# First mixer's attention: values stationary, probabilities streamed

## The chip, the cores and the metric

The kernel runs on one core of a Trainium2 chip, and the other seven cores are not used. Its time is the device time of one launch, in microseconds. The core has a matrix engine (TensorE, PE in the profile), a vector engine (VectorE, DVE), an activation engine (ScalarE, ACT), GpSimd (POOL), and SyncE (SP), which issues most of the transfers. Sixteen DMA engines carry all transfers. Matrix products are written to eight PSUM banks of 128 partitions by 512 f32; everything else is in SBUF, 128 partitions wide.

## The reference

The program is two two-layer networks in a row on 256 tokens of width 1024. The change touches only the first layer's mixer of the first network, a windowed attention with a sink beside a gated token-mixing part:

```python
p = sink_softmax(concat([s_loc, s_ctx], -1), sink)       # s: 128 queries x (256 own keys + 256 context keys), per head
o = einsum('bhgqk,bkhd->bqhgd', p[..., :span], vn) + einsum('bhgqk,bkhd->bqhgd', p[..., span:], v_ctx)
y = concat([attn, mix], -1) @ w_out                      # attn: 512 wide (8 heads of 64), mix: 512 wide
x = x + g1 * y
```

There are eight query heads and two key/value heads (four query heads share one), and g1, like five other rows of the layer (shifts, scales, gates), is a product of the conditioning vector with a 1024x1024 block of `mod_w`.

## The kernel before

`first_block` holds the whole first mixer. Tokens come in two tiles T of 128. The input projection is seven blocks of 256 columns, the output projection four; each block of weights (1 MB) is split by ScalarE (`make_high`, a cast) and VectorE (`make_low`, a subtraction) into a high and a low half, and TensorE takes three products of them for f32 precision (L712, 48 passes a block). Weight blocks land in a ring of six slots, and a slot is loaded again when the block in it is done; here the probabilities of the attention lie in four of these slots, so that the first two blocks of the output projection can be loaded only when the first tile's heads are mixed (`mixed`), and the other two when all are.

The attention has 16 units: for each tile T, for c in 0 to 3, head c and head 4 + c. A unit is 128 queries by 512 keys:

- `score` (L758) on TensorE between the projections, then `mask` on VectorE (L961: scale, window, maximum), `shift`, and `exps` on ScalarE (L872, with the row's sum on the side), in place in the ring.
- `turn_probs` (L776) turns a unit's four 128x128 pieces by TensorE into a PSUM bank; a copy brings them back to SBUF (`PT`, four places), by VectorE for the eight units of T = 0 (L1092), by ScalarE for the eight of T = 1 (L917).
- `mix` (L786) takes the turned probabilities as the stationary operand, 128x128, and streams 64 columns of values: four products, eight passes in f32. The heads of a tile come out as 128 tokens by 512 columns in bank 4 + T.
- `scale` (L973 to L981) on VectorE divides the whole tile by the sums as it leaves PSUM, into `cat`.
- `turn_cat` (L794) turns `cat` into the layout that the output projection needs, four pieces at a time: `TURNS` 0 and 1 are the heads of the two tiles, 2 and 3 the gated half. `high_cat` (ScalarE, L882) and `low_cat` (VectorE, L1020) split what was turned.

TensorE's order is written out by hand (L806 to L853): turns run two units ahead of mixes, single products of `mod_w` chunks (`rows.multiply`, L276) stand between them, then `mix_tokens` (the gated half's token mixing, L801), the last turns, and the four blocks of the output projection. VectorE's order is L1046 to L1124. Two kinds of `mod_w` transfer run beside all this: chunks of 1 MB that TensorE multiplies (ring of two), and halves of 512 KB that VectorE accumulates (`rows.accumulate`, L312 and L315, ring of three). A transfer into a ring is issued by SyncE only when what was there before has been used: `fetch` waits for multiplies, `fetch_halves` for accumulates. SyncE's order is L634 to L683, and it issues strictly in it. After the output projection the program goes on with `experts`: its first transfers are twelve 1 MB chunks (`load_late`, L349), then 512 gathers of expert rows.

Of the kernel before, what the change touches and what calls it, by code (L numbers as in the profile page):

```python
# [576 lines left out]
def first_block(kit, dram, rows, vec, bias, shared, first_root):  # L577
# [10 lines left out]
    with contextlib.ExitStack() as stack:  # L588
# [38 lines left out]
        gi0 = gate_in.n  # L627
        squares, half_done = kit.count("squares_summed"), kit.count("last_block_half_done")
        last_of = lambda T: (bank(no - 1)[:, 0, :], kit.bank[4][:, 0:BLK])[T]

        with nc.Block() as block:
            @block.sync
            def _(sp):
# [52 lines left out]
            def _(pe):  # L686
# [19 lines left out]
                def product(b, out, between={}, ready=at_once, steps=every):  # L706
                    pe.wait_ge(split.sem, p0 + b + 1)
                    hi, lo = (a[b % 2].rearrange("p (k n) -> p k n", k=KD) for a in (w_hi, w_lo))
                    for T, k in steps:
                        ready(T, k)  # L710
                        for n, (w, t) in enumerate([(lo, x_hi), (hi, x_lo), (hi, x_hi)]):
                            mm = nc.tensor.matmul(out[:, T, :], t[:, k, T * P:(T + 1) * P], w[:, k, :],  # L712
                                                  start=(k == 0 and n == 0), stop=(k == KD - 1 and n == 2), skip_group_check=True)
# [53 lines left out]
                def turn_probs(j):  # L767
# [6 lines left out]
                    pe.wait_ge(exped.sem, x0 + j + j // HEADS + 1)  # L774
# [5 lines left out]
                def mix(j):  # L780
                    T, h = units[j]
                    wait_copied(j)
                    a = h // GQA * HD
                    for c in range(4):
                        values = proj[:, c, Q_W + KV_W + a:Q_W + KV_W + a + HD] if c < NT else kvc[:, c - NT, KV_W + a:KV_W + a + HD]
                        mm = nc.tensor.matmul(kit.bank[4 + T][:, h * HD:(h + 1) * HD], PT[:, j % 4, c, :], values,  # L786
                                              start=(c == 0), stop=(c == 3))
                    mixed.up(mm)

                def turn_cat(j):  # L790
                    T, k = TURNS[j]
                    pe.wait_ge(written.sem, w0 + {0: 1, 1: 2, 2: 4, 3: 4}[j])
# [44 lines left out]
                turn_cat(1)  # L837
# [3244 lines left out]
```

## Time and profile before

| what | value |
|---|---|
| time, median of 3 runs | 2685.62 us (2680.95 to 2693.99) |
| span of the profiled execution | 2685.7 us |
| TensorE busy | 2368.8 us, 88% |
| VectorE busy | 1851.2 us, 69% |
| ScalarE busy | 1218.2 us, 45% |
| data moved | 811.27 MB, mean 302 GB/s |

The page gives the span of the profiled execution, from its first to its last instruction, and no other time of it. Busy time counts a matrix pass from its start to its modelled end, and passes overlap, so the distance from start to start tells more than the duration of one. In a timeline a row is a run of like instructions of one engine: start, length, engine, line, operation, tiles, shapes and their number; in brackets stands the idle time before it and what ended that.

### The profile page before, as it was taken

To read this page: it belongs to the slowest core of one execution; us is meant where nothing else is said; L and a number is where in the kernel's file an instruction comes from. 1 tells how busy PE (TensorE), PEld (TensorE's weight loads), DVE (VectorE), ACT (ScalarE), POOL (GpSimd) and SP (SyncE) were. 2 spreads that over 40 slices of the span, in tenths; PEclk is the share of its full clock that TensorE was granted. 3 is DMA by queue.
4 is the path that set the end of the run, shared out by engine and by line. 5 is a ranking of instruction groups with operands and counts; after the bars stand their busy time and mean duration, and the time that the engine had idled before them with its cause. 6 is when DMAs were issued, how large, how long until landed. Compare 5 with 4: busy or idle time off the path is not lost. (4 is left out here: it accounts for less than half of the span.)

```text
span 2685.7 us, 35259 instructions
## 1 busy us (share of the span) xinstructions
PE 2368.8 (88%) x12931; PEld 1574.4 (59%) x12932; DVE 1851.2 (69%) x3447; ACT 1218.2 (45%) x2591; POOL 640.2 (24%) x547
## 2 busy tenths in 40 slices
PE   6988778888888988888778799999999998968999
PEld 4774333443334444343332278898888887856887
DVE  4768776678567776867765566675666666797665
ACT  3433434444445544444434454456445444445543
POOL 0003444453444444455544300000000000003000
PEclk9999999999999999999999999999999999988999
DMA  9799999999999999999999945542555554312553
GB/s 390 282 385 418 404 427 427 422 427 426 424 404 412 389 423 414 426 427 427 427 423 425 427 158 187 187 157 95 184 185 179 188 187 167 104 50 112 186 185 114
DMA packets 121706, 811.27 MB, mean 302 GB/s; under 512 B 15713, under 2 KB 18825, under 8 KB 26584
## 3 DMA queue, kind: packets, MB, share of 16 engines
q0 software_dynamic: 74160, 540.05, 48.2%
q1 hardware_dynamic: 47400, 269.32, 27.9%
q8 instruction: 85, 1.39, 0.2%
q14 instruction: 61, 0.50, 0.0%
HBM read 807.12 MB, written 1.15 MB: 301 GB/s over the span
## 5 line engine op out<-in xcount | busy, mean ns | idle before, releaser
L1451 PE MATMUL bank<-rows,diag 128*128 128x512 f32 (+1 forms) x2060 | 995.2, 620 | 216.3 <-ACT diag L1607 215.9
L1849 DVE CUSTOM_DVE_ANT_0 rows<-rows,h 128x1024 f32<-128x1024 f32 (+1 forms) x512 | 620.0, 1224 | 360.4 <-DMA rows<-in_peer_rows,idx 354.4
L1451 PEld LDWEIGHTS bank<-rows,diag 128*128 128x128 f32 (+1 forms) x2060 | 371.5, 194 | 743.0 <-ACT diag L1607 421.8
L1330 POOL DMA_INDIRECT rows<-in_peer_rows,idx x512 | 604.7, 1181 | 747.3 <-PE bank L1451 685.9
L1598 ACT ACTIVATE picks<-picks 128x1 f32<-128x1 f32 (+1 forms) x512 | 103.3, 202 | 638.9 <-DVE picks L1849 618.3
L2194 PE MATMUL bank<-hT_pair,halves 128*128 128x512 f32 x864 | 307.2, 398 | 0.4 <-DVE hT_pair L2072 0.4
L2195 PE MATMUL bank<-hT_pair,halves 128*128 128x256 f32 x864 | 242.2, 280 | 0.0
L1607 ACT ACTIVATE diag<-const_table,picks 128x128 f32<-128x128 f32 (+1 forms) x512 | 205.5, 401 | 48.0 <-ACT picks L1602 1.1
L2128 DVE TENSOR_TENSOR halves<-weight_ring,halves 128x2048 fp32r<-128x2048 f32 x73 | 167.0, 2288 | 72.3 <-ACT halves L2123 72.1
L2194 PEld LDWEIGHTS bank<-hT_pair,halves 128*128 128x128 f32 x864 | 162.3, 188 | 40.8 <-DVE hT_pair L2072 1.0
L1363 PE MATMUL bank<-halves_b,halves_a 128*128 128x256 f32 x912 | 171.5, 330 | 0.6 <-issue 0.6
L2195 PEld LDWEIGHTS bank<-hT_pair,halves 128*128 128x128 f32 x864 | 163.1, 189 | 0.8
L1602 ACT ACTIVATE picks<-picks 128x1 f32<-128x1 f32 (+1 forms) x512 | 150.7, 294 | 18.9 <-ACT picks L1598 0.4
L2123 ACT CAST halves<-weight_ring 128x2048 fp32r<-128x2048 f32 x73 | 139.4, 1911 | 42.9 <-PE bank L2203 27.0
L1363 PEld LDWEIGHTS bank<-halves_b,halves_a 128*128 128x128 f32 x912 | 124.3, 190 | 56.5 <-issue 56.5
L2128 DVE TENSOR_TENSOR halves_b<-weight_ring,halves_b 128x2048 fp32r<-128x2048 f32 x36 | 82.5, 2291 | 64.0 <-ACT halves_b L2123 64.0
L2194 PE MATMUL bank<-hT_pair,halves_b 128*128 128x512 f32 x336 | 119.4, 398 | 1.4 <-DVE work L2304 1.4
L3801 POOL MEMSET weight_ring<- 128x1024 f32 x1 | 1.0, 952 | 498.4 <-POOLq L3037 498.4
L2203 PE MATMUL bank<-halves_a,hidden 128*128 128x512 f32 x320 | 103.7, 395 | 0.0
L2128 DVE TENSOR_TENSOR halves_a<-weight_ring,halves_a 128x2048 fp32r<-128x2048 f32 x36 | 82.4, 2289 | 25.0 <-ACT halves_a L2123 25.0
L2123 ACT CAST halves_a<-weight_ring 128x2048 fp32r<-128x2048 f32 x36 | 68.9, 1914 | 59.3 <-PE bank L2203 57.4
L2195 PE MATMUL bank<-hT_pair,halves_b 128*128 128x256 f32 x336 | 94.2, 280 | 0.0
(592 smaller groups left out, 3761.8 us busy)
## 6 DMA issues: line engine op xcount, KB each, us to landing
weight_ring<-in_ffn_w_gate SPq DMA_DIRECT2D x44, 1024.0 KB, 5.0
weight_ring<-in_ffn_w_up SPq DMA_DIRECT2D x44, 1024.0 KB, 4.8
weight_ring<-in_ffn_w_down SPq DMA_DIRECT2D x44, 1024.0 KB, 4.8
mod_ring<-in_mod_w SPq DMA_DIRECT2D x16, 1024.0 KB, 8.8
weight_ring<-in_peer_w_q SPq DMA_DIRECT2D x16, 1024.0 KB, 9.5
half_ring<-in_mod_w SPq DMA_DIRECT2D x24, 512.0 KB, 6.9
rows<-in_mod_w SPq DMA_DIRECT2D x12, 1024.0 KB, 9.1
weight_ring<-in_attn_w_in SPq DMA_DIRECT2D x12, 1024.0 KB, 4.8
```

What stands on the lines that cost most here:

```text
L1330: nc.gpsimd.indirect_dma_start(ring[:, s], None, dram["peer_rows"], bass.IndirectOffsetOnAxis(ap=idx[:, T, n:n + 1], axis=0)).then_inc(row ...
L1363: mm = nc.tensor.matmul(kit.bank[hh % 2][:, half * SEQ:(half + 1) * SEQ], w[:, k, half * P:(half + 1) * P], t[:, :, k, :], start=(k == 0 a ...
L1451: mm = nc.tensor.matmul(bank[:, :], diag[0:n, j % DIAG_SLOTS], ring[0:n, j % ROW_SLOTS, D + half * 512:D + (half + 1) * 512], start=(j in ...
L1598: gelued.up(nc.scalar.activation(its_dot, its_dot, ACT.Gelu_apprx_tanh))
L1602: scaled.up(nc.scalar.activation(its_weight, its_dot, ACT.Copy, scale=its_gate))
L1607: weighed.up(nc.scalar.activation(diag[r, j % DIAG_SLOTS], eye[r], ACT.Copy, scale=its_weight))
L1849: dotted.up(nc.vector.tensor_tensor_reduce(out=ring[r, s, 0:D], in0=ring[r, s, 0:D], in1=its_h, scale=1.0, scalar=0.0, op0=ALU.mult, op1=A ...
L2123: self.kit.nc.scalar.copy(hi, w).then_inc(self.high_made.sem, 1)
L2128: self.kit.nc.vector.tensor_tensor(lo, w, hi.bitcast(F32), ALU.subtract).then_inc(self.split.sem, 1)
L2194: nc.tensor.matmul(bank[:, :], w_hi[:, k, cols], halves.pair[:, k, :], start=(k == 0), stop=False, skip_group_check=True)
L2195: mm = nc.tensor.matmul(bank[:, SEQ:2 * SEQ], w_lo[:, k, cols], halves.hi[:, k, :], start=False, stop=(k == KD - 1), skip_group_check=True)
L2203: mm = self.kit.nc.tensor.matmul(self.kit.bank[4 + 2 * T + half][:, :], hidden[:, f % 2, s, T * P:(T + 1) * P], w[:, s, half * 512:(half + ...
```

## The change

- `mix` now takes a pair of units (heads c and 4 + c of one tile). The values (128 keys by 64) are the stationary operand, and the turned probabilities (128 keys by 128 queries) are streamed. The two heads go to partitions 0 to 63 and 64 to 127 of bank 4 + T, so that the heads come out turned, as the projection wants them; the rows of `attn_out_w` are put in that order on the host. `turn_cat` of the heads, `scale` and its write to `cat` fall away: `high_cat` and `low_cat` read banks 4 and 5 directly.
- The division moves ahead of the turns: `factor` makes the reciprocals, then ScalarE scales the eight units of T = 0 in place (between emptying banks 5 and 6), and VectorE those of T = 1 (`even`, between its copies).
- ScalarE does the exponentials of T = 1 before the two gelus, and `make_high` of the first output block before its copies of the last two units.
- The first output block is taken in two halves, the heads of both tiles before `mix_tokens`, the gated parts at the end.
- SyncE issues the first two output blocks before the store of row (0, 5) and three chunk loads together; the last three half loads go behind the last output blocks. On VectorE, of the six accumulates of the last halves, which stood 3, 1, 1 and 1, three now stand ahead of each of the first two gated sums.

```diff
@@ sync
-                rows.store(sp, (0, 5))
-                rows.fetch(sp, 1)
-                rows.fetch_halves(sp, 3)
                 sp.wait_ge(mixed.sem, mi0 + HEADS)
                 W.issue(sp, b0 + nb + 2)
-                rows.fetch(sp, 2)
+                rows.store(sp, (0, 5))
+                rows.fetch(sp, 3)
                 sp.wait_ge(mixed.sem, mi0 + len(units))
                 W.issue(sp, b0 + nb + no)
+                rows.fetch_halves(sp, 3)
@@ tensor
-                    pe.wait_ge(exped.sem, x0 + j + j // HEADS + 1)
+                    if j < HEADS:
+                        pe.wait_ge(evened.sem, ev0 + j + 1)
+                    else:
+                        pe.wait_ge(evened_dve.sem, ed0 + j - HEADS + 1)
...
-                def mix(j):
-                    T, h = units[j]
-                    wait_copied(j)
-                    a = h // GQA * HD
-                    for c in range(4):
-                        values = proj[:, c, Q_W + KV_W + a:Q_W + KV_W + a + HD] if c < NT else kvc[:, c - NT, KV_W + a:KV_W + a + HD]
-                        mm = nc.tensor.matmul(kit.bank[4 + T][:, h * HD:(h + 1) * HD], PT[:, j % 4, c, :], values,
-                                              start=(c == 0), stop=(c == 3))
-                    mixed.up(mm)
+                def mix(pair):
+                    T, c = pair // GQA, pair % GQA
+                    wait_copied(2 * pair)
+                    wait_copied(2 * pair + 1)
+                    for s in range(4):
+                        for v in range(2):
+                            a = v * HD
+                            values = proj[:, s, Q_W + KV_W + a:Q_W + KV_W + a + HD] if s < NT else kvc[:, s - NT, KV_W + a:KV_W + a + HD]
+                            mm = nc.tensor.matmul(kit.bank[4 + T][a:a + HD, c * P:(c + 1) * P], values, PT[:, (2 * pair + v) % 4, s, :],
+                                                  start=(s == 0), stop=(s == 3), skip_group_check=True)
+                            if s == 3:
+                                mixed.up(mm)
...
-                for j in range(len(units)):
+                for j in range(0, len(units), 2):
                     if j + 2 < len(units):
                         turn_probs(j + 2)
-                    mix(j)
-                    if j in (3, 9, 12):
+                        turn_probs(j + 3)
+                    mix(j // 2)
+                    if j in (4, 8, 12):
                         rows.multiply(pe, 1)
-                    if j == HEADS + 3:
-                        turn_cat(0)
...
+                first_half = [(T, k) for T in range(NT) for k in range(4)]
+                product(nb, bank(0), ready=ready, steps=first_half, starts=((0, 0),))
                 mix_tokens()
-                turn_cat(1)
-                wait_copied(2 * HEADS - 1)
-                product(nb, bank(0), ready=ready, steps=every[:4])
+                rows.multiply(pe, 1)
                 turn_cat(2)
                 turn_cat(3)
-                rows.multiply(pe, 2)
-                product(nb, bank(0), ready=ready, steps=every[4:]).then_inc(W.multiplied, 1)
+                rows.multiply(pe, 1)
+                product(nb, bank(0), ready=ready, steps=[(T, k + 4) for T, k in first_half], starts=()).then_inc(W.multiplied, 1)
@@ scalar
                 empty(5)
+                for u in range(HEADS):
+                    if u == 0:
+                        act.wait_ge(factored.sem, f0 + 1)
+                    evened.up(nc.scalar.activation(probs(u), probs(u), ACT.Copy, scale=soft[:, 7, u:u + 1]))
+                exps(1, 0, 2)
                 empty(6)
+                exps(1, 2, HEADS)
                 act.wait_ge(emptied.sem, emptied_at(6))
                 for a in (v0, u0):
                     gelued.up(nc.scalar.activation(proj[:, :, a:a + A_W], proj[:, :, a:a + A_W], ACT.Gelu_apprx_tanh))
-                exps(1)
                 for j in range(HEADS, 2 * HEADS):
...
-                    if j == HEADS + 4:
+                    if j == HEADS + 3:
                         high_cat(0)
                     if j == HEADS + 5:
+                        make_high(nb)
+                    if j == HEADS + 6:
                         kit.roots(act, [(stat[:, 3], stat[:, 2])])
-                    if j == HEADS + 6:
-                        make_high(nb)
@@ vector
+                def even(u):
+                    dve.wait_ge(factored.sem, f0 + 2)
+                    evened_dve.up(nc.vector.tensor_scalar(probs(u), probs(u), soft[:, 7, u:u + 1], None, ALU.mult))
...
                 mask(11)
+                factor(0)
                 rows.accumulate(dve, 2)
...
                 for j in range(HEADS):
+                    if j == 3:
+                        factor(1)
                     dve.wait_ge(probs_turned.sem, pt0 + j + 1)
...
-                rows.accumulate(dve, 3)
-                scale(0)
+                    for u in {3: (0,), 4: (1,), 5: (2,), 6: (3,), 7: (4, 5, 6, 7)}.get(j, ()):
+                        even(HEADS + u)
                 normal = norm_values()
                 next(normal)
-                rows.accumulate(dve, 1)
                 low_cat(0)
+                make_low(nb)
                 next(normal)
-                make_low(nb)
-                scale(1)
+                low_cat(1)
                 join(0)
                 join(1)
                 rows.add(dve, 4)
-                for j in range(1, 4):
-                    low_cat(j)
+                low_cat(2)
+                low_cat(3)
                 make_low(nb + 1)
                 for j in range(no):
                     if j < 2:
-                        rows.accumulate(dve, 1)
+                        rows.accumulate(dve, 3)
```

## Rows read from the trace of the kernel before

**Rows 1.** The page: span and instructions.
```profile
span 2685.7 us, 35259 instructions
```
**Rows 2.** Busy us (instructions) by stretch; then TensorE's granted clock, DMA share, GB/s.
```profile
132.00:150.00 18.00, 17.15 (x177) 14.38 (x177) 15.81 (x28) 9.21 (x12) 0.00 (x0) 1.00 0.97 383
150.00:176.00 26.00, 23.81 (x218) 22.38 (x217) 19.16 (x19) 7.31 (x7) 0.02 (x1) 1.00 0.95 386
```
**Rows 3.** Timeline of TensorE from 121 to 179 us: start, length, what.
```profile
121.31 0.61 PE L786 MATMUL bank<-kvc,vectors 128*128 128x64 f32 x4
...
122.59 0.61 PE L786 MATMUL bank<-kvc,vectors 128*128 128x64 f32 x4
123.13 1.07 PE L276 MATMUL bank<-mod_ring,c_wide 128*32 128x256 f32 x16
124.13 0.65 PE L776 MATMUL bank<-const_table,weight_ring 128*128 128x128 f32 x4
...
142.59 1.11 PE L801 MATMUL bank<-proj,ws 128*128 128x128 f32 x8
...
153.89 0.28 PE L712 MATMUL bank<-halves_b,x_high 128*128 128x256 f32 x1
...
165.50 1.93 PE L276 MATMUL bank<-mod_ring,c_wide 128*32 128x256 f32 x32
...
167.80 0.38 PE L700 MATMUL bank<-halves_b,x_high 128*128 128x256 f32 x1
...
178.82 1.97 PE L1345 MATMUL bank<-const_table,h 128*128 128x128 f32 x8 [5.01 <-DVE h L1805]
```
**Rows 4.** Timeline of VectorE from 115 to 175 us.
```profile
115.04 0.75 DVE L312 TENSOR_SCALAR hT<-half_ring,c_wide 128x1024 f32<-128x1024 f32 x1 [1.35 <-DMA half_ring<-in_mod_w]
116.31 1.28 DVE L315 SCALAR_TENSOR_TENSOR hT<-half_ring,c_wide,hT 128x1024 f32<-128x1024 f32 x1 [0.51 <-DMA half_ring<-in_mod_w]
117.51 1.88 DVE L1092 COPY vectors<-bank 128x512 f32<-128x512 f32 x3
...
141.14 2.29 DVE L936 TENSOR_TENSOR halves_a<-weight_ring,halves_a 128x2048 fp32r<-128x2048 f32 x1 [0.67 <-ACT halves_a L863]
...
174.50 0.42 DVE L1042 TENSOR_TENSOR x_res<-x_res,kvc 128x256 f32<-128x256 f32 x1
```
**Rows 5.** Line L2565: durations in ns (least, median, most), first and last start, forms.
```profile
L2565 PEld LDWEIGHTS bank<-weight_ring,stick_values x16: 133/137/137, 1857.5 to 1858.7; 128*64 128x64 f32 x16
L2565 PE MATMUL bank<-weight_ring,stick_values x16: 272/326/430, 1857.5 to 1858.8; 128*64 128x256 f32 x8, 128*64 128x128 f32 x8
```
**Rows 6.** Timeline of ScalarE from 127 to 142 us.
```profile
127.39 0.59 ACT L917 COPY vectors<-bank 128x512 f32<-128x512 f32 x1 [1.89 <-PE bank L776]
...
139.21 1.90 ACT L863 CAST halves_a<-weight_ring 128x2048 fp32r<-128x2048 f32 x1
```
**Rows 7.** Timeline of SyncE's issues from 124 to 175 us.
```profile
124.26 0.32 SPq L371 DMA_DIRECT2D mod_ring<-in_mod_w  x1
128.02 3.10 SPq L376 DMA_DIRECT2D half_ring<-in_mod_w  x3
131.25 0.82 SPq L214 DMA_DIRECT2D weight_ring<-in_attn_out_w  x2
...
142.79 0.80 SPq L214 DMA_DIRECT2D weight_ring<-in_attn_out_w  x2
...
148.75 1.20 SPq L371 DMA_DIRECT2D mod_ring<-in_mod_w  x2
149.99 24.18 SPq L214 DMA_DIRECT2D weight_ring<-in_peer_w_q  x6
```
**Rows 8.** DMA issued at 178.93: its size and us to landing.
```profile
rows<-in_mod_w SPq DMA_DIRECT2D x1, 1024.0 KB, 4.8
```
**Rows 9.** Stretches behind the block, columns as in rows 2.
```profile
178.00:182.00 4.00, 2.50 (x11) 2.10 (x12) 3.93 (x6) 1.17 (x2) 0.07 (x1) 0.50 0.60 192
...
186.00:190.00 4.00, 3.69 (x31) 2.43 (x32) 0.00 (x0) 0.00 (x0) 0.00 (x0) 0.74 1.01 428
```

More of the change, by code:

```diff
@@ L627, in first_block @@
         gi0 = gate_in.n
+        factored, evened = kit.count("best_exped_probs_factored"), kit.count("gates_ready_probs_scaled")
+        evened_dve = kit.count("halves_ranked_probs_scaled")
+        f0, ev0, ed0 = factored.n, evened.n, evened_dve.n
         squares, half_done = kit.count("squares_summed"), kit.count("last_block_half_done")
@@ L704, in last_product, with product @@
                     mm.then_inc(W.multiplied, 1)
-                def product(b, out, between={}, ready=at_once, steps=every):
+                def product(b, out, between={}, ready=at_once, steps=every, starts=((0, 0), (1, 0))):
                     pe.wait_ge(split.sem, p0 + b + 1)
@@ L712, in product @@
                             mm = nc.tensor.matmul(out[:, T, :], t[:, k, T * P:(T + 1) * P], w[:, k, :],
-                                                  start=(k == 0 and n == 0), stop=(k == KD - 1 and n == 2), skip_group_check=True)
+                                                  start=((T, k) in starts and n == 0), stop=(k == KD - 1 and n == 2), skip_group_check=True)
                         if (T, k) in between:
@@ L867, in empty, with exps @@
                     emptied.up(nc.scalar.copy(proj[:, :, IN_ORDER[b] * BLK:(IN_ORDER[b] + 1) * BLK], bank(b)))
-                def exps(T):
+                def exps(T, a=0, b=HEADS):
                     act.wait_ge(shifted.sem, n0 + 2 * T + 2)
-                    for u in range(T * HEADS, (T + 1) * HEADS):
+                    for u in range(T * HEADS + a, T * HEADS + b):
                         exped.up(nc.scalar.activation(probs(u), probs(u), ACT.Exp, bias=soft[:, 2, u:u + 1], accum_out=soft[:, 4, u:u + 1]))
-                    exped.up(nc.scalar.activation(soft_of(5, T), soft_of(3, T), ACT.Exp))
+                    if b == HEADS:
+                        exped.up(nc.scalar.activation(soft_of(5, T), soft_of(3, T), ACT.Exp))
                 def turn_out(dst, n, src):
@@ L880, in high_cat @@
                     T, k = TURNS[j]
-                    act.wait_ge(turned.sem, t0 + 6 + j)
+                    if j < 2:
+                        act.wait_ge(mixed.sem, mi0 + HEADS * (j + 1))
+                    else:
+                        act.wait_ge(turned.sem, t0 + 4 + j)
                     cat_high.up(nc.scalar.copy(x_hi[:, k:k + 4, T * P:(T + 1) * P],
@@ L971, in shift, with factor @@
                     shifted.up(nc.vector.tensor_scalar(soft_of(2, T), soft_of(1, T), -1.0, None, ALU.mult))
-                def scale(T):
+                def factor(T):
                     dve.wait_ge(exped.sem, x0 + (HEADS + 1) * (T + 1))
                     kit.dve(nc.vector.tensor_tensor(soft_of(6, T), soft_of(5, T), soft_of(4, T), ALU.add))
-                    kit.dve(nc.vector.reciprocal(soft_of(7, T), soft_of(6, T)))
-                    dve.wait_ge(mixed.sem, mi0 + HEADS * (T + 1))
-                    by_pair = lambda a: a.rearrange("p (v c d) -> p c v d", v=2, d=HD)
-                    written.up(nc.vector.tensor_tensor(
-                        by_pair(cat[:, T, 0:Q_W]), by_pair(kit.bank[4 + T][:, :]),
-                        soft_of(7, T).rearrange("p (c v) -> p c v", v=2).unsqueeze(3).to_broadcast([P, GQA, 2, HD]), ALU.mult))
+                    factored.up(nc.vector.reciprocal(soft_of(7, T), soft_of(6, T)))
+                def even(u):
+                    dve.wait_ge(factored.sem, f0 + 2)
+                    evened_dve.up(nc.vector.tensor_scalar(probs(u), probs(u), soft[:, 7, u:u + 1], None, ALU.mult))
                 def norm_values():
@@ L1186, in experts @@
          "loaded", "squares_summed", "tile_normed", "turned", "turned_high", "turned_out_dve", "block_high_made",
-         "block_split", "head_queried", "bank_emptied", "keys_scored", "key_scores_copied", "halves_ranked", "best_shifted",
-         "best_exped", "experts_chosen", "gates_ready", "row_dotted", "dot_gelued", "dot_scaled", "row_weighed", "row_summed"))
+         "block_split", "head_queried", "bank_emptied", "keys_scored", "key_scores_copied", "halves_ranked_probs_scaled", "best_shifted",
+         "best_exped_probs_factored", "experts_chosen", "gates_ready_probs_scaled", "row_dotted", "dot_gelued", "dot_scaled", "row_weighed", "row_summed"))
     keys_in, tables_in, late_in, edge_moved = (kit.count(n) for n in (
@@ L4034 @@
         elif name in BLOCKED:
+            if name == "attn_out_w":
+                heads = a[..., :Q_W, :].reshape(2, GQA, HD, D).swapaxes(0, 1).reshape(a.shape[:-2] + (Q_W, D))
+                a = _np.concatenate([heads, a[..., Q_W:, :]], -2)
             a = a.reshape(a.shape[:-2] + (KD, P, a.shape[-1] // BLK, BLK))
```

2 lines of the change are left out of this document (1 added, 1 removed).

## The prediction

> **What bounds the kernel now.** I read the page first, then the busy times by stretch, then TensorE's, VectorE's, ScalarE's and SyncE's rows of the attention in order of time. The span is 2685.7 us [rows 1]; the three runs have their median at 2685.62, and the page gives no time around the span, so the sum below is made against 2685.7. The change lies between 96 and 178 us. There TensorE is busy nearly throughout, and so are the DMA engines: 0.97 and 0.95 of the time from 132 to 176 us, at 383 and 386 GB/s [rows 2]. Two things run close together: TensorE's order of work, and SyncE's queue, which feeds it. After this block the kernel loads 12 MB of late rows and then gathers expert rows through the same DMA engines, in series with the block: what the block's end gains or loses, the kernel's end gains or loses.
>
> In the attention TensorE sets the pace: a head costs a turn (4 passes) and a mix (8 passes), 1.28 us from one head's last four passes to the next one's, 0.107 a pass. The mixes end at 142.6, the first block of the output projection at 153.9 [rows 3], and the last gated sum at 174.9 [rows 4].
>
> **The change part by part.**
>
> *Mix.* The passes stay 16 for a pair of heads, but each loads 64 columns of values and streams 128 columns of probabilities, for the two column halves of the array in turn. The nearest row is the f32 product at L2565: stationary 128x64, eight passes of 256 and eight of 128 columns, into alternating halves; its 16 starts lie within 1.3 us [rows 5], 0.087 us apart, 0.058 at 128 columns. So 16 passes cost 0.93 us. Upper bound: today's 0.107 a pass, 1.71. I take 0.93, from the row of the same shape. Entering and leaving a tiled product costs more: around the modulation multiply (L276) the next starts come 0.54 and 1.00 us on, where 0.43 (four passes) and 0.86 (32 such passes take 1.93, 16 take 1.07) are due [rows 3]: 0.25 a round trip, bounds 0 and 0.4. A pair is then 0.86 (turns) + 0.93 + 0.25 = 2.04 us, against 2.56: over eight pairs 4.2 us less. Two turns of finished heads leave TensorE: 8 passes, 0.9 us.
>
> *Division.* ScalarE's eight scalings of the first tile cost at most 0.59 each (a copy of that size [rows 6]), 4.7 us; they lie between ScalarE's fifth and sixth emptying of a projection bank, where it now waits for TensorE: nothing. Without that cover the first turns would wait for them. VectorE's eight of the second tile cost about 0.4 each (half of the 0.75 of a 128x1024 scaling [rows 4]), between its copies; with two copies (1.88 for three [rows 4]) a pair takes it 2.05 us, just TensorE's pace. Its first copy still starts at 117.5, since the accumulates ahead of it wait for DMA [rows 4]. The first mix waits for two copies instead of one, 0.6 us. One activation table load is saved, off the path.
>
> *Attention on TensorE.* Walked through: first mix 118.85; the first tile's four mixes done at 127.0; then 2.04 a pair and 1.0 a multiply. SyncE may issue the first two projection blocks once the first tile is mixed, at 127.1 instead of 131.25 [rows 7]. A lone 1 MB transfer lands 4.8 us after its issue [rows 8], queued ones follow at 2.45 us (1.05 MB at 428 GB/s [rows 9]): blocks at 131.9 and 134.4, and behind them, at 136.9, the modulation chunk that the last multiply inside the loop needs. Before, that chunk was issued at 124.26, ahead of the blocks [rows 7]. TensorE comes to this multiply at about 134 and waits 2.9 us; the last mix is done at 139.1 instead of 142.6: 3.5 gained of 5.1. ScalarE's cast of the first block (1.90 us [rows 6]), now ahead of its last two copies, waits for that landing at 131.9 and hides in the same wait.
>
> *To the end of the first projection block.* Finished heads come straight from PSUM: their cast (0.6), subtraction (0.7) and hand-overs hide behind the first tile's four steps (1.45 us); the second tile's steps 1.45, token mixing 1.95, a multiply 1.0, 0.3 of waiting for the join with the gates, two turns 0.9, a multiply 1.0, eight steps 2.9, and 0.1: 11.1 us, as today's 11.3 (142.6 to 153.9). End 150.2, 3.6 us early.
>
> *What is late next.* Two moves bite. (1) The gate half's casts now end only 2.5 us before that end, so the split of the second block (1.90 on ScalarE, 2.29 on VectorE [rows 4, 6]) is ready at 151.2: 1.0 us gone. (2) Of six accumulates at 1.28 us [rows 4], four stood ahead of this point and one ahead of each of two gated sums; now three stand ahead of each. The first three run 151.2 to 155.05, the gated sum to 156.5, the split of the third block to 158.75: the third product starts at 158.85, though the second ended at 157.05. It ends at 164.6, only 0.8 us ahead of today's 165.4.
>
> The same accumulates hold SyncE. Its last three half loads stood ahead of the projection blocks (128.02 [rows 7]) and now stand behind them all; each waits until the half that used its slot is accumulated: 152.5, 153.75, 155.05. Queued behind them on SyncE are four row loads (today between the blocks of 142.79 and the chunks of 148.75), a row store, the last two modulation chunks, and the query weights (today from 149.99 [rows 7]). The DMA engines, which worked through this time, have nothing from about 148, when the last projection blocks land, to 152.5. From there in order: halves landed by 158.8 (half a transfer sooner after their issue than 4.8), four row loads by 164.4 (0.52 MB at 386 GB/s [rows 2], 1.4 each), the chunks at 166.9 and 169.3, the first query block at 171.8. TensorE, free at 164.6, waits 2.3 us, multiplies 1.0, waits 1.4, multiplies 1.0, reduces 0.6 and runs the last product, 5.85: 176.8, against 173.65 (167.80 [rows 3] and as much). The cast and split of the query block are done at 177.1, the last sum at 178.0 against 174.9: 3.1 late. The query weights fill the queue until 184.0, so the first late rows land at 186.5 instead of 183.7 (178.93 and 4.8 [rows 8]): nothing more is lost there.
>
> **Sum:** 2685.7 - 3.6 (to 150.2) + 1.0 + 1.8 (second and third product) + 3.7 (two waits for chunks) + 0.3 (hand-overs at them) = 2688.9, rounded to 2689.
>
> A rule of the Trainium skill speaks against the mix: "TensorE: Matmul & The Clock Gate", Part 3 (what overlaps and what doesn't), has a weight load run beside a matmul only where the two use different row groups, and both halves of this mix use all rows. L2565's rows disagree: loads of 137 ns, starts 87 ns apart [rows 5]. By the rule the sum would be the second rival's 2697, by the rows 2689.
>
> **Rivals.** *The gain survives* (0.28). If the chunks come in time or the accumulates run earlier, the 3.6 us at 150.2 stay: 2682; with the splits' 2.8 still lost, 2685. For it: VectorE is busy only 19.2 of 26 us from 150 [rows 2], so there is room. Against it: its order is fixed, the first accumulate stands behind the split of the second block, and an accumulate must precede each half load.
>
> *Loads don't overlap* (0.08; slower than before). If a half's 8 passes pay load and stream, 0.137 + 0.109 each, a mix is 1.97 and a pair 3.1 us, 0.52 over today. After eight pairs the last mix ends at 147, 8 us behind the forecast, and all behind it moves along: 2697. It decides from 2.56 a pair on. Rows 5 speak against it.
>
> *The clock falls* (0.08). After 173.6 TensorE idles for 5.0 us [rows 3], and the granted clock is then 0.50 [rows 9], the lower level of 1.2 GHz. The new waits (2.3 and 1.4 us) stand just ahead of the last product; if they did the same, its 5.85 us would double: 2695. Against it: they are shorter, and the clock is 1.00 from 132 to 176 [rows 2].
>
> *The division doesn't do what it says* (0.04): ScalarE's scalings late, the first turns waiting for them; at most 4.7 us more, 2694.
>
> **Numbers.** The forecast has 0.52, its own range is 2685 to 2693. Every case alone lies within 13.4 us, the 0.5% that is about what a measurement of this kernel can tell from no change: same 0.93. Slower 0.04 takes two of the slow cases together, faster 0.03 a first rival with more than is seen here. The range goes from 2679 (the first rival, no switching cost, 2 us less, and a microsecond off the wait at 134) to 2697 (the second).
>
> **What would show it.** Right: the last mix near 139; turns of a pair 2.04 us after the pair before, plus multiplies; TensorE waiting for a modulation chunk near 134 and again ahead of the reduction; half loads issued after 152; DMA idle around 150. Wrong: pairs at 2.6 or more; no wait for chunks; the last gated sum before 174.

## The result, and the profile after

| what | before | after |
|---|---|---|
| time, median | 2690.02 us (7 runs, 2680.95 to 2693.99) | 2699.26 us (7 runs, 2693.18 to 2704.01) |
| span of the profiled execution | 2685.7 us | 2702.2 us |
| the block: from the modulation multiplication ahead of the reduction (L276; the reduction is L297) to the end of the last gated sum | 60.6 us | 68.4 us |

The ratio is 1.0036, with an interval of 1.0024 to 1.0049: 6.5 to 13.2 us slower, which lies within the 0.5% that was given 0.93. The forecast was 3.3 us slower, 2689.0; the measured median lies 2.3 us above the end of the range. Of the 10.3 us between forecast and median, 4.3 are the base: the sum starts from 2685.7, the span of the profiled execution, and the median of the seven runs of before is 2690.02. (A time is some 1.8 us above its span: the profiled execution of after has 2704.01 and 2702.2.) The other 5.9 are the step itself: 9.2 us instead of 3.3. Either error alone would have left the median inside the range.

Ahead of the change the programs are the same, and the profiled execution of after is already 1.15 us later there (a modulation multiplication at 94.61 instead of 93.46); at the reduction it is still 1.14 (116.36 instead of 115.22). To compare a time below with one of the forecast, take 1.14 off. The two profiled executions end 16.5 us apart; beyond the block single executions of like programs differ by several us, so the reading stays with the block and the first gathers behind it.

TensorE in the attention and up to the last product, kernel after:

```profile
125.72 1.09 PE L781 MATMUL bank<-const_table,weight_ring 128*128 128x128 f32 x8
126.74 0.66 PE L793 MATMUL bank<-vectors,proj 128*64 128x128 f32 x8
127.23 0.61 PE L793 MATMUL bank<-vectors,kvc 128*64 128x128 f32 x8
127.77 1.09 PE L781 MATMUL bank<-const_table,weight_ring 128*128 128x128 f32 x8
...
137.74 1.07 PE L276 MATMUL bank<-mod_ring,c_wide 128*32 128x256 f32 x16 [2.76 <-DMA mod_ring<-in_mod_w]
...
139.77 0.39 PE L714 MATMUL bank<-halves_a,x_high 128*128 128x256 f32 x1
...
146.54 1.07 PE L276 MATMUL bank<-mod_ring,c_wide 128*32 128x256 f32 x16 [1.78 <-DVE mod_line L326]
...
161.22 0.36 PE L714 MATMUL bank<-halves_a,x_high 128*128 128x256 f32 x1 [1.72 <-DVE halves_a L953]
...
171.48 1.93 PE L276 MATMUL bank<-mod_ring,c_wide 128*32 128x256 f32 x16 [4.28 <-DMA mod_ring<-in_mod_w]
173.94 1.93 PE L276 MATMUL bank<-mod_ring,c_wide 128*32 128x256 f32 x16 [0.52 <-DMA mod_ring<-in_mod_w]
175.64 1.08 PE L297 MATMUL bank<-hT,ones 128*32 128x256 f32 x8
```

A pair of heads takes 2.05 us from turns to turns (125.72 to 127.77), and the mixes are done at 139.77 instead of 142.6 [rows 3]: the attention is faster. Four waits stand out. Those of 2.76 us and of 1.72 (ahead of the third product, where 1.8 were put down) were forecast; one, of 1.78, was not; and one, forecast at 2.3, is 4.28 and leaves slow passes behind it: 16 of them take 1.93 us, the reduction 1.08. Where before these came at full clock without a wait, they took 1.93 for 32 [rows 3].

VectorE from the join with the gates on, kernel after:

```profile
143.91 2.16 DVE L1026 SCALAR_TENSOR_TENSOR h<-bank,bs,proj 128x128 f32<-128x128 f32 x8 [2.69 <-PE bank L809]
145.99 0.41 DVE L326 TENSOR_TENSOR mod_line<-mod_line,bank 128x256 f32<-128x256 f32 x1
...
151.15 2.29 DVE L953 TENSOR_TENSOR halves_b<-weight_ring,halves_b 128x2048 fp32r<-128x2048 f32 x1 [1.00 <-ACT halves_b L871]
153.35 4.06 DVE L315 SCALAR_TENSOR_TENSOR hT<-half_ring,c_wide,hT 128x1024 f32<-128x1024 f32 x3
...
183.46 0.42 DVE L1058 TENSOR_TENSOR x_res<-x_res,kvc 128x256 f32<-128x256 f32 x1
```

The add of a modulation line (L326) stands behind the eight operations of the join (L1026), and the multiplication at 146.54 waits for it. The accumulates (L315) run at 153.35, behind the split of the second block. SyncE's last half loads wait for them; its issues, the landing times of those loads, and the stretches, kernel after (columns as in [rows 7] and [rows 2]):

```profile
129.29 9.91 SPq L371 DMA_DIRECT2D mod_ring<-in_mod_w  x3
139.90 1.07 SPq L214 DMA_DIRECT2D weight_ring<-in_attn_out_w  x2
154.66 3.11 SPq L376 DMA_DIRECT2D half_ring<-in_mod_w  x3
...
160.75 1.09 SPq L371 DMA_DIRECT2D mod_ring<-in_mod_w  x2
161.89 21.24 SPq L214 DMA_DIRECT2D weight_ring<-in_peer_w_q  x6
...
188.88 3.53 SPq L349 DMA_DIRECT2D rows<-in_mod_w  x7
```

```profile
L376 SPq DMA_DIRECT2D half_ring<-in_mod_w x3: 328/328/328, 154.7 to 157.4; - x3
...
DMA to landing us min/median/max: 3.6/5.8/6.0
```

```profile
150.00:154.00 4.00, 3.30 (x28) 3.10 (x27) 3.00 (x3) 2.23 (x2) 0.00 (x0) 1.00 0.02 4
154.00:158.00 4.00, 4.00 (x35) 4.00 (x35) 3.79 (x4) 0.79 (x1) 0.00 (x0) 1.00 0.49 143
158.00:162.00 4.00, 2.28 (x19) 2.11 (x18) 3.93 (x4) 1.90 (x1) 0.00 (x0) 1.00 0.91 271
...
166.00:170.00 4.00, 1.21 (x11) 1.00 (x9) 3.93 (x4) 0.00 (x0) 0.00 (x0) 1.00 1.03 428
170.00:174.00 4.00, 2.00 (x20) 0.66 (x24) 0.03 (x1) 0.00 (x0) 0.00 (x0) 0.51 1.02 430
```

SyncE issues nothing from 140.97 to 154.66, and from 150 to 154 the DMA engines move 4 GB/s. They are then behind: at 166 to 174 they run at 430 GB/s, and TensorE is busy 3.21 of 8 us, waiting for the chunks that were issued at 160.75. Its granted clock falls to 0.51, about the lower of its two levels (1.2 GHz). So the reader sees where the gain of the attention goes: into a hole in the transfers around 150 that is paid for at 167.

### The profile page after: what moved, and what is told of

It is laid out like the page before. It is cut to its first block and busy times, and to the rows that moved or that the text cites. A ratio compares the mean times of both kernels' runs of the same rounds, so it can differ in the third digit from the quotient of the medians.

```text
span 2702.2 us, 35262 instructions
## 1 busy us (share of the span) xinstructions
PE 2372.0 (88%) x12923; PEld 1570.5 (58%) x12924; DVE 1853.5 (69%) x3453; ACT 1221.6 (45%) x2598; POOL 642.2 (24%) x547
## 3 DMA queue, kind: packets, MB, share of 16 engines
q8 instruction: 85, 1.39, 0.2%
HBM read 807.12 MB, written 1.15 MB: 299 GB/s over the span
## 5 line engine op out<-in xcount | busy, mean ns | idle before, releaser
L2141 ACT CAST halves_a<-weight_ring 128x2048 fp32r<-128x2048 f32 x36 | 68.9, 1914 | 59.8 <-PE bank L2221 57.9
```

Source lines behind the costliest of these rows:

```text
L2141: self.kit.nc.scalar.copy(hi, w).then_inc(self.high_made.sem, 1)
```

## The experiments

In all of them the block is counted as above, and the first gather from the start of the reduction (before: 91.6 us, after: 100.05). Each was timed beside runs of the kernel before on its own chip (medians 2689.6, 2689.3 and 2689.9).

**Only the move of the half loads, in the kernel before.** The attention stays as it was.

```diff
@@ sync, kernel before
                 rows.store(sp, (0, 5))
                 rows.fetch(sp, 1)
-                rows.fetch_halves(sp, 3)
                 ...
                 W.issue(sp, b0 + nb + no)
+                rows.fetch_halves(sp, 3)
@@ vector
-                rows.accumulate(dve, 3)
                 scale(0)
                 ...
-                rows.accumulate(dve, 1)
                 low_cat(0)
                 ...
                     if j < 2:
-                        rows.accumulate(dve, 1)
+                        rows.accumulate(dve, 3)
```

> Kernel before, with only the half loads and accumulates moved as in the changed kernel: SyncE's last three half loads behind the last output blocks, VectorE's six accumulates three and three ahead of the first two gated sums. Queue theory: SyncE stands still from 143 to about 154, TensorE waits for modulation chunks ahead of the last product, block 67 to 70 us instead of 60.6, time 1.003 of before. Rival (the streamed mix costs it): block stays at 60 to 61, time 1.000. Second rival (VectorE's accumulates delay the third product, SyncE's order does nothing): block 62 to 63.

Measured: 2698.85 us, ratio 1.0039 (1.0026 to 1.0053); block 69.1, first gather 102.3. TensorE and SyncE of this kernel:

```profile
172.14 1.94 PE L276 MATMUL bank<-mod_ring,c_wide 128*32 128x256 f32 x16 [4.11 <-DMA mod_ring<-in_mod_w]
174.61 1.94 PE L276 MATMUL bank<-mod_ring,c_wide 128*32 128x256 f32 x16 [0.54 <-DMA mod_ring<-in_mod_w]
```

```profile
155.50 3.11 SPq L376 DMA_DIRECT2D half_ring<-in_mod_w  x3
```

The move alone makes the same two waits, the same slow passes and the whole loss of time. The block of this execution holds 1.0 us that isn't the move's: the clock fell earlier as well (0.83 and 0.74 from 140 to 148 us), and the second half of the first output block starts 35.3 us after the reduction, 34.3 in the kernel before.

**The reverse: the change, with the half loads spread out again.** One accumulate at a time on VectorE, ahead of the split of the first output block and behind it, and the half loads among the other issues.

```diff
@@ sync, kernel after
-                rows.fetch(sp, 3)
+                rows.fetch(sp, 2)
+                rows.fetch_halves(sp, 1)
+                rows.fetch(sp, 1)
                 ...
-                rows.fetch_halves(sp, 3)
+                rows.fetch_halves(sp, 2)
@@ vector
                 low_cat(0)
+                rows.accumulate(dve, 1)
                 make_low(nb)
                 next(normal)
+                rows.accumulate(dve, 1)
                 low_cat(1)
+                rows.accumulate(dve, 1)
                 ...
                 rows.add(dve, 4)
+                rows.accumulate(dve, 1)
                 ...
-                        rows.accumulate(dve, 3)
+                        rows.accumulate(dve, 1)
```

> Changed kernel, but the last six accumulates of gate halves are put into VectorE's idle gaps (one behind each low half of the heads, one behind the token-normalisation, one behind the join, one ahead of each of the first two gated sums), and SyncE issues their three half loads among the chunk loads and behind the output blocks as the accumulates allow. Measure beside the time: the block's length from the reduction ahead of the attention (L297, 114.3 in the kernel before, 115.5 in the changed one) to the end of the last gated sum; it is 60.6 us before and 68.4 changed. Queue theory (SyncE is held by the late accumulates, so the last two modulation chunks and the query weights come late): no wait of TensorE for chunks ahead of the last product, block 58.5 to 60.5, time 0.998 to 1.000 of before. Rival (the streamed mix and its new order cost the time themselves): block stays near 68, time 1.0036 of before.

Measured: 2687.80 us, 0.9996 (0.9987 to 1.0006); block 60.5, first gather 90.8. TensorE no longer waits ahead of the reduction, and the clock holds there:

```profile
138.41 1.32 PE L276 MATMUL bank<-mod_ring,c_wide 128*32 128x256 f32 x16 [2.66 <-DMA mod_ring<-in_mod_w]
...
167.33 1.93 PE L276 MATMUL bank<-mod_ring,c_wide 128*32 128x256 f32 x32
169.08 0.61 PE L297 MATMUL bank<-hT,ones 128*32 128x256 f32 x8
```

With the loads in time the change loses nothing, but its own gain isn't there either: TensorE still waits 2.66 us for the chunk at 138 and 1.78 for VectorE's add. Part of it this execution lost to the clock: it fell behind the wait at 138 (0.52 from 139 to 141 us), and the second half of the first output block starts 34.7 us after the reduction instead of 33.3 in the kernel after. So some 1.4 of the 60.5 us are this execution's, not the program's.

**The change, with the two chunks issued ahead of the half loads.**

```diff
                 W.issue(sp, b0 + nb + no)
+                rows.fetch(sp, 2)
                 rows.fetch_halves(sp, 3)
```

> Changed kernel with one move on SyncE: the last two modulation chunks are issued ahead of the three half loads; VectorE's accumulates stay late. Queue theory: the chunk waits ahead of the last product are gone, and the block then ends by the query block's landing and the splits, near 61 to 63 us (68.4 changed). If VectorE's late accumulates are the cause: third product and all behind it as in the changed kernel, block 67 to 68.

Measured: 2695.12 us, 1.0020 (1.0008 to 1.0032); block 61.6, first gather 98.1. The chunks' waits are gone and 6.8 of the 7.8 us of the block are back, but the time gets back only some 4. SyncE of this kernel, its issues and then its waits from 170 to 190 us (total, times, longest):

```profile
155.29 3.10 SPq L376 DMA_DIRECT2D half_ring<-in_mod_w  x3
...
176.47 1.02 SPq L390 DMA_DIRECT2D mod_rows<-mod_line  x2
...
185.18 0.80 SPq L349 DMA_DIRECT2D rows<-in_mod_w  x2
```

```profile
SPq L349 <- DMA mod_rows<-mod_line: 6.6, 1, 6.6
```

The same wait in the kernel before:

```profile
SPq L349 <- DMA mod_rows<-mod_line: 2.6, 1, 2.6
```

The late rows (L349) wait 6.6 us for two row stores of 4 KB issued at 176.47. The half loads, still late, have pushed the six query blocks back, and the small stores stand behind these in the queue: the last query block lands 9.0 us after its issue, 5.0 in the kernel before. In this execution a delay of the transfers is thus carried past the block even where TensorE has caught up. The size is uncertain: in the profiles of the versions with the half loads spread this wait is 2.5 to 4.0 us.

**The spread half loads and the add ahead of the join.**

```diff
@@ vector, beside the edit of the spread half loads
                 low_cat(1)
+                rows.add(dve, 4)
                 ...
                 join(1)
-                rows.add(dve, 4)
```

> As the kernel with the accumulates spread, and VectorE adds the third product row (the add that TensorE's multiply behind the token mixing waits for) ahead of the join instead of behind it. Queue theory with that wait as a term of its own: TensorE's 1.8 us wait at this multiply is gone, the first output block ends about 1 us sooner, and the block is 57.5 to 59.5 us, 0.997 to 0.999 of before. If the wait at the multiply was covered by the join anyway: no difference from the spread kernel.

Measured: 2685.79 us, 0.9990 (0.9980 to 1.0000); block 57.9, 2.7 shorter than before, but first gather 91.65, as before. TensorE of this kernel:

```profile
146.39 1.07 PE L276 MATMUL bank<-mod_ring,c_wide 128*32 128x256 f32 x16
147.82 1.09 PE L804 MATMUL bank<-const_table,h 128*128 128x128 f32 x8 [0.36 <-DVE h L1028]
...
189.15 7.76 PE L1387 MATMUL bank<-halves_b,halves_a 128*128 128x256 f32 x48
```

The same query product in the kernel before:

```profile
188.17 6.02 PE L1363 MATMUL bank<-halves_b,halves_a 128*128 128x256 f32 x48
```

The wait of 1.78 is gone, 0.36 is left. Of the 2.6 us between this block and the one without the early add, about half is the add; the rest is the clock, which did not fall behind the wait at 139 in this execution. What is gained at the block's end is given back in this one profile by the first query product, whose 48 passes take 7.76 us here and 6.02 in the kernel before, and by a late row that comes 1.1 us later behind the block.

**The add alone, in the kernel after.** The same move of `rows.add(dve, 4)`, nothing else; it ran once.

> The changed kernel with VectorE's add of the modulation line ahead of the join instead of behind it, and nothing else. Theory (that wait of 1.78 us delays the first projection block, hence the accumulates, hence the last half loads and all that is queued behind them): the first block ends 1.1 us earlier, the half loads are issued and the two chunks land 1.0 us earlier against the reduction, and the block falls from 68.4 to 67.4 us. Rival (the half loads are late for their own sake, and the wait is hidden by them): the half loads are issued as before and the block stays at 68.4.

Measured: 2702.99 us (one run); block 69.2, half loads 38.1 us after the reduction instead of 38.3. The wait is gone, but the block did not shrink. TensorE of this kernel:

```profile
137.67 1.40 PE L276 MATMUL bank<-mod_ring,c_wide 128*32 128x256 f32 x16 [2.54 <-DMA mod_ring<-in_mod_w]
...
171.26 1.07 PE L276 MATMUL bank<-mod_ring,c_wide 128*32 128x256 f32 x16 [4.09 <-DMA mod_ring<-in_mod_w]
173.74 1.94 PE L276 MATMUL bank<-mod_ring,c_wide 128*32 128x256 f32 x16 [1.40 <-DMA mod_ring<-in_mod_w]
```

In this execution the clock fell already behind the wait at 137.67, which cost the mixes what the add gave; the first block's second half starts 0.2 us earlier instead of 1.1, and the half loads are issued 0.2 earlier with it. That they follow the first block holds: in the four versions with this order of VectorE (after, chunks first, this one and the next) they are issued 4.96 or 4.97 us after its second half starts, whether that is 33.2 or 34.7 us after the reduction. The size of the term is better seen between runs in which the clock did not fall there: with the spread half loads and the add ahead of the join (the run before this one) the second half of the first block starts 32.05 us after the reduction, with the chunks ahead (no such edit) 33.40 and in the kernel after 33.33, so about 1.3 us. These runs differ in the half loads too.

**The change, with TensorE kept busy in the long wait.** Twenty idle passes ahead of the last two chunks.

```diff
                     if j == 2:
+                        kit.keep_clock(kit.bank[5], 20)
                         rows.multiply(pe, 2)
                         rows.reduce(pe, 2)
```

> The changed kernel, with 20 passes of idle matmul (512 columns, constants into a free bank) on TensorE where it waits 4.3 us for the next-to-last modulation chunk. Theory (the wait halves the clock, and that is one of the three parts of the miss): the two multiplications behind the wait take 1.07 us each instead of 1.93, the reduction 0.61 instead of 1.08, the wait between the two multiplications grows to 1.4 us, the last product starts 1.3 us earlier, and the block from the multiplication ahead of the reduction to the last gated sum is 67.1 us instead of 68.4; the time falls by about 1 us, 2698. Rival (they are slow because the DMA engines write beside them): still 1.93, 1.93 and 1.08, block 68.4.

Measured: 2701.32 us, 1.0041 (1.0027 to 1.0055); block 68.5. TensorE of this kernel:

```profile
137.37 1.93 PE L276 MATMUL bank<-mod_ring,c_wide 128*32 128x256 f32 x16 [2.62 <-DMA mod_ring<-in_mod_w]
...
168.16 4.49 PE L183 MATMUL bank<-const_table 128*128 128x512 bf16 x20
172.77 1.07 PE L276 MATMUL bank<-mod_ring,c_wide 128*32 128x256 f32 x16
175.21 1.07 PE L276 MATMUL bank<-mod_ring,c_wide 128*32 128x256 f32 x16 [1.37 <-DMA mod_ring<-in_mod_w]
176.10 0.61 PE L297 MATMUL bank<-hT,ones 128*32 128x256 f32 x8
```

The slow passes are the clock's: with the engine busy they take 1.07 and 0.61 in this execution. From the issue of the half loads to the last product it is 20.9 us here and 22.0 in the kernel after, so 1.1 us of the miss. The block is no shorter because this execution lost 1.35 us ahead of the half loads, where its clock fell at 137.37, as in the run above. The time shows no gain.

**The rest of the 2.7 us.** Five versions of the spread half loads with the early add, each with one or two more edits: idle passes in the 5 us that TensorE waits behind the block (22) and in the next wait (8); the first two late rows multiplied behind the first query product; both, without the 8; and the chunk of 138 issued ahead of the first two output blocks, alone and with the late rows moved.

```diff
@@ tensor (experts), idle passes
+            kit.keep_clock(kit.bank[5], 22)
             for j, (T, k) in enumerate(jobs):
                 ...
+            kit.keep_clock(kit.bank[5], 8)
             late_rows(0, 2)
@@ tensor (experts), late rows behind the product
-            late_rows(0, 2)
             ...
             query(0, 0, 1)
             score(0)
-            late_rows(2, late)
+            late_rows(0, late)
@@ sync (first_block), chunk ahead of the output blocks
+                rows.fetch(sp, 1)
                 sp.wait_ge(mixed.sem, mi0 + HEADS)
                 W.issue(sp, b0 + nb + 2)
                 rows.store(sp, (0, 5))
-                rows.fetch(sp, 2)
+                rows.fetch(sp, 1)
```

> The best version so far (half loads between the accumulates, VectorE's add ahead of the join), with idle matmuls on TensorE in the 5.0 us ahead of the normed input's turns (22 passes) and in the wait for the first late row (8 passes). Its block is 2.7 us shorter than that of the kernel before, yet its first gather came no earlier against the reduction. Theory A (the clock: after the 5 us idle it stays at 0.50 until 192.6, in the kernel before until 188, and the query product takes 7.76 instead of 6.02 us): product at 5.8 to 6.0, first gather 2.5 us earlier, at 89 us after the reduction, time 2783 less 100, 2683. Theory B (the DMA engines' backlog: the late rows land no sooner): the product is shorter, but the first gather stays within 0.5 us of 91.65, time 2685.8.

> The best version so far, with the first two late rows multiplied behind the first query product instead of ahead of it. Theory A (the path to the gathers goes through TensorE's order: wait for a late row, two multiplications, product): the product starts at 185 instead of 189, the first gather comes 3 to 4 us earlier, about 88 us after the reduction, time about 2682; the product runs at half clock for longer. Theory B (the DMA backlog sets the gathers): the product is earlier but the first gather within 0.5 us of 91.65, time 2685.8.

> The two edits together: idle matmuls in the 5 us ahead of the normed input's turns, and the first two late rows multiplied behind the first query product. Theory A: product from about 183.5 at full clock, 5.9 us, first gather 5 to 6 us earlier, about 86 us after the reduction, time about 2680. Theory B: first gather within 0.5 us of 91.65, time 2685.8.

> The best version so far (half loads between the accumulates, VectorE's add ahead of the join), with the modulation chunk that TensorE waits 2.6 us for inside the mixes issued by SyncE ahead of the first two projection blocks instead of behind them. Theory (SyncE's order is all there is to that wait): the chunk is issued when its slot comes free, about 11 us after the reduction, 3.5 us sooner; the wait of 2.63 us goes, the block from the multiplication ahead of the reduction to the last gated sum falls from 57.9 to about 55.3 us; the time from 2685.8 to between 2683.5 and 2685.8, as what follows the block gives back some of it. Rival (the blocks then come 2.4 us later, and ScalarE's cast of the first one holds up its last copies): the wait moves to the turns or mixes behind it and the block stays within 0.5 us of 57.9.

> As the run before, and the first two late rows multiplied behind the first query product. Theory: block 55.3 us and the first gather about 85 us after the reduction (87.3 with the late rows' move alone, 91.65 without both); time about 2684. Rival (what is gained ahead of the gathers is lost within the gathers): time 2686 to 2688, as with the late rows' move alone.

| version | block | first gather | time, median | ratio to before |
|---|---|---|---|---|
| idle passes | 59.2 | 89.2 | 2693.00 | 1.0013 (1.0002 to 1.0024) |
| late rows behind | 57.8 | 87.3 | 2687.86 | 0.9990 (0.9980 to 1.0000) |
| both | 59.4 | 88.4 | 2693.85 | 1.0012 (1.0003 to 1.0021) |
| chunk ahead of the blocks | 59.0 | 89.4 | 2687.32 | 0.9996 (0.9985 to 1.0006) |
| chunk ahead and late rows behind | 58.75 | 89.1 | 2685.22 | 0.9984 (0.9975 to 0.9993) |

The query product with the idle passes, and with the chunk ahead of the blocks, which has none:

```profile
187.04 6.01 PE L1389 MATMUL bank<-halves_b,halves_a 128*128 128x256 f32 x48
```

```profile
187.89 6.01 PE L1388 MATMUL bank<-halves_b,halves_a 128*128 128x256 f32 x48
```

With idle passes the product takes 6.01 us and the first gather comes 2.4 us earlier, as the clock theory has it; but 6.01 is reached without them too, and with both edits the product takes 7.48, so that the idle passes set its time is not shown. With the late rows moved the first gather comes 4.3 earlier. So it is not the DMA engines alone that hold the gathers. But the time does not follow: both versions with idle passes are slower than before, and where they lose it these profiles don't show; from the start of the last gather to the end single executions differ by 7 us (1148 to 1155). About a us of the longer blocks with idle passes is the clock behind the wait at 138 again (1.80 and 1.93 us for sixteen passes, 1.07 with the late rows moved alone).

The chunk ahead of the blocks went the rival's way: its wait is gone and another stands in its place. The block is even 1.1 us longer than without this edit.

```profile
135.72 1.07 PE L276 MATMUL bank<-mod_ring,c_wide 128*32 128x256 f32 x16
139.34 0.86 PE L796 MATMUL bank<-vectors,proj 128*64 128x128 f32 x8 [2.55 <-ACT vectors L937]
```

ScalarE's cast of the first output block stands ahead of its last two copies and waits for the block, which now comes behind the chunk. The last version has the lowest ratio and is the only one whose interval lies wholly below before: 4.3 us (1.9 to 6.7), some 14 below the change as it was made. It overlaps the intervals of two others (the early add, the late rows behind), so that it is the best of them is not shown. Its time is near the 2684 expected, but by luck: block and first gather are 3.5 and 4.1 us longer than the expectation had them.

## Why the prediction was right or wrong

- **Mix: right.** 2.05 us a pair against 2.04 forecast, and the last mix at 138.6 (139.77 less 1.14) against 139.1. The rival that loads don't overlap is out: 3.1 us a pair was its price. The rule of the Trainium skill behind it ("TensorE: Matmul & The Clock Gate", Part 3) is not borne out for this shape.
- **Division: right.** ScalarE's eight scalings take 5.01 us, a little over the 4.7 put down as the most, and hide: the kernel after is 1.15 us late ahead of them and 1.14 at the reduction behind them. This is their row in the kernel after:

```profile
106.62 5.01 ACT L924 ACTIVATE weight_ring<-weight_ring,soft 128x512 f32<-128x512 f32 x8
```

- **"TensorE comes to this multiply at about 134 and waits 2.9 us": right,** 2.76.
- **"A multiply 1.0" inside the end of the first block: a wait was missed.** The chunk there is the first of a new line, and its multiplication waits for VectorE's add, which stands behind the join: 1.78 us, where 0.3 were put down for the join. The first block ends at 151.5 instead of 150.2, and with it the first half load is issued 1.0 us later than forecast (153.5 instead of 152.5). The runs with an undisturbed clock put this wait at about 1.3 us.
- **"Halves landed by 158.8 (half a transfer sooner after their issue than 4.8)": the step that failed.** 3.6 us was taken from a lone 1 MB load. The first half does land 3.6 us after its issue, the other two take 6.0 and 5.8, and the last lands at 162.1 (163.25 less 1.14): 3.3 late, of which 1.0 is the issue of the first and 2.3 what comes behind it (0.2 because the loads follow 1.39 us apart instead of 1.28, 2.1 the landing). What stands behind it went as forecast: the first chunk lands 8.2 us after the halves (8.1 forecast). The right price stood in the trace of the kernel before, where the three half loads of 128.02 [rows 7] are issued just as close together:

```profile
L376 SPq DMA_DIRECT2D half_ring<-in_mod_w x3: 327/328/386, 128.0 to 130.8; - x3
DMA to landing us min/median/max: 3.6/5.6/5.7
```

So the landing does not come from the hole in the transfers. Why the second and third half need close to 6 us, while the engines move 143 GB/s, was not tried and stays open.
- **"The clock falls", held as a rival at 0.08: partly true.** It fell in the wait of 4.28 us, not for the last product but for the two multiplications and the reduction ahead of it: 1.1 us.
- **The sum.** The term for the two waits for chunks was 3.7 us, and the block was to be 3.1 longer; it is 7.8 longer. Of the 4.7 missing, 1.0 comes from the missed wait, 2.3 from the halves' landing (with the 0.2 of their spacing), 1.1 from the clock, 0.3 from the rest. The first two are worked out from the rows of the two kernels; the third was seen in one execution with TensorE kept busy. The step was missed by 5.9 us, so 1.2 lie behind the block, where the prediction had "nothing more is lost": 0.6 up to the first gather (8.4 us later against the reduction, the block 7.8 longer), the other 0.6 not traced.
- **"What the block's end gains or loses, the kernel's end gains or loses": true of the loss, not of a gain.** With the chunks first the block got 6.8 us back and the time some 4; with the spread half loads and the early add the block ends 2.7 us sooner than before and the first gather comes no sooner.
- **"The gain survives" (0.28), and "the accumulates run earlier, the 3.6 us at 150.2 stay": half true.** With the accumulates spread and the add moved the block is 2.7 us shorter, and the time 2685.79 instead of 2689.6 (ratio 0.9990, interval up to 1.0000).
- **The mechanism** that the queue of half loads, not the attention, decides, was right and is shown from both sides: the move alone costs 9 us, taking it back removes the loss.

## What to carry to other kernels

When transfers are moved behind work that waits, follow the engine's order to the operation that frees their slot, and then what is queued behind them: a hole in the transfers (in the kernel after the DMA engines are busy 0.05 of the time from 148 to 152 us and 0.00 to 154) can come back as a wait when the engines are full later. Take the landing time of a load from rows of the same size and the same neighbours, not from a lone one. And look for every semaphore that the moved step's neighbours wait on: here a single add behind a join held up TensorE for 1.78 of the 4.0 us that the attention had gained.

## What the runs showed of the hardware

- The clock after a short wait differs between executions of the same instructions. Behind the wait at 138, 2.5 to 2.9 us in nine of the versions, sixteen passes took 1.07 us in four of the profiles (after, chunks first, early add, late rows behind) and 1.32 to 1.93 in five; behind one of 4.1 to 4.3 us they took 1.93, 1.94 and 1.07. Half clock at such a place costs 1.0 to 1.4 us, and a single profile doesn't tell whether it is the program's.
- With idle passes ahead of the late rows the first gather came 2.4 us earlier (89.2 instead of 91.65 us after the reduction), and yet the kernel was slower (2693.0 instead of 2685.8 us, ratios 1.0013 and 0.9990). The cause is open.
- Half loads of 512 KB issued 1.4 us apart land 3.4 to 3.6 us after their issue (the first) and 5.5 to 6.4 (the second and third), in the kernel before as in five versions with the late half loads.
